# Routing of a mixture of experts: logits ahead of the transposes, transposes around the counts, and wide products between the narrow ones

**Trace summary.** How to read it: one execution, slowest core, us unless ns; L and a number is a source line. 1 busy time by engine, 2 the same in 40 slices (tenths; PEclk the granted TensorE clock), 3 DMA queues, 4 the chain that set the end, 5 groups by cost and what they waited for, 6 DMA issues and landing times.

```text
span 1762.3 us, 26169 instructions
## 1 busy us (share of the span) xinstructions
PE 1653.3 (94%) x10536; PEld 1319.4 (75%) x10536; DVE 993.9 (56%) x1650; ACT 606.0 (34%) x780; POOL 26.8 (2%) x50
## 2 busy tenths in 40 slices
PE   7999999999999999999999999999989788778876
PEld 6999858899988999888989988999954344334433
DVE  7777655677766777865478775788331111111112
ACT  5333344434336333464443334653421000000001
POOL 3000001100000000000000000000000000000000
PEclk9999999999999999999999999999989999999989
DMA  7545442445554554543155445332689999999995
GB/s 278 185 179 180 181 177 73 179 179 183 194 220 160 195 193 179 191 168 145 72 198 194 180 179 215 128 123 74 253 364 421 421 422 422 422 422 422 422 422 223
DMA packets 48375, 415.65 MB, mean 236 GB/s; under 512 B 5520, under 2 KB 5552, under 8 KB 6704
## 3 DMA queue, kind: packets, MB, share of 16 engines
q1 hardware_dynamic: 48240, 414.61, 60.1%
q10 hardware_dynamic: 64, 0.03, 0.0%
HBM read 413.54 MB, written 1.05 MB: 235 GB/s over the span
## 4 chain that ended last, share of the span: by engine, by line
PE 76%; DMA 18%; DVE 3%; ACT 2%; issue 1%; SPq 0%; DVEq 0%; ACTq 0%
PE bank L528 68%; DMA sb_moe_ring<-experts 17%; PE bank L1216 6%; DVE sb_ring_lo L1964 1%; DMA sb_ring<-weights 1%; ACT sb_high L1483 1%; PE bank L706 1%; PE bank L803 0%; DMA sb_h<-xT 0%; SPq L468 0%; DVE sb_gate_r L2025 0%; PE bank L724 0%; DVE sb_x_parts L1993 0%; DVE sb_lnv L2000 0%; ACT sb_x_parts L1494 0%
## 5 line engine op out<-in xcount | busy, mean ns | idle before, releaser
L528 PE MATMUL bank<-sb_x_parts,sb_high 128*128 128x512 f32 (+1 forms) x1792 | 564.5, 372 | 3.1 <-DVE sb_ring_lo L1964 3.0
L528 PE MATMUL bank<-sb_x_parts,sb_ring_lo 128*128 128x256 f32 x1632 | 460.5, 282 | 0.0
L1964 DVE TENSOR_TENSOR sb_ring_lo<-sb_ring,sb_high 128x2304 fp32r<-128x2304 f32 (+4 forms) x184 | 352.7, 1918 | 128.3 <-ACT sb_high L1483 127.5
L528 PEld LDWEIGHTS bank<-sb_x_parts,sb_high 128*128 128x128 f32 x1792 | 323.2, 189 | 63.9 <-DVE sb_ring_lo L1964 4.2
L1483 ACT ACTIVATE sb_high<-sb_ring 128x3072 fp32r<-128x3072 f32 x100 | 275.5, 2755 | 145.5 <-PE bank L528 117.7
L528 PEld LDWEIGHTS bank<-sb_x_parts,sb_ring_lo 128*128 128x128 f32 x1632 | 309.8, 190 | 0.2
L528 PE MATMUL bank<-sb_act_hi,sb_ring_lo 128*128 128x256 f32 x704 | 197.7, 281 | 0.0
L528 PE MATMUL bank<-sb_act_hi,sb_high 128*128 128x256 f32 x680 | 191.3, 281 | 1.0 <-DVE sb_ring_lo L1964 0.5
L528 PE MATMUL bank<-sb_act_lo,sb_high 128*128 128x256 f32 x680 | 190.3, 280 | 0.0
L1216 PE MATMUL bank<-sb_moe_ring,sb_act 128*32 128x512 f32 x512 | 133.5, 670 | 44.2 <-DMA sb_moe_ring<-experts 43.7
L1525 ACT ACTIVATE sb_expg<-sb_gate_r 128x256 f32<-128x256 f32 x88 | 36.8, 418 | 348.5 <-DVE sb_gate_r L2027 348.5
(11 more groups left out here) (384 smaller groups left out, 1927.0 us busy)
## 6 DMA issues: line engine op xcount, KB each, us to landing
sb_ring<-weights SPq DMA_DIRECT2D x133, 1536.0 KB, 6.5
sb_moe_ring<-experts SPq DMA_DIRECT2D x187, 1024.0 KB, 21.3
sb_qk<-experts SPq DMA_DIRECT2D x4, 1024.0 KB, 14.9
sb_h<-xT SPq DMA_DIRECT2D x2, 512.0 KB, 7.0
sb_ring<-weights SPq DMA_DIRECT2D x2, 512.0 KB, 7.8
sb_oT<-experts SPq DMA_DIRECT2D x1, 1024.0 KB, 15.8
sb_pin<-pT SPq DMA_DIRECT2D x1, 512.0 KB, 17.8
outT<-sb_hn SPq DMA_DIRECT2D x1, 512.0 KB, 2.8
```

Of the source, the lines that this page charges most:

```text
L528: ins = nc.tensor.matmul(o, l, r, start=start, stop=stop, skip_group_check=True)
L1964: return V.tensor_tensor(ring_lo[:, n % RING, cols], ring[:, n % RING, cols], high_of(n)[:, cols].bitcast(F32), ALU.subtract)
```

**Starting point.**

| what | value |
|---|---|
| time before, median of 3 runs | 1764.56 us (1763.73 to 1764.81) |
| the profiled execution's own time, its span | 1764.02 us, 1762.3 us |
| TensorE, VectorE, ScalarE busy | 94%, 56%, 34% |
| granted TensorE clock, mean | 0.984 |
| chain that ended last: TensorE, DMA | 76%, 18% |
| of it, DMA sb_moe_ring<-experts | 17% |
| DMA share, 1284 to 1296 us | 0.98 to 1.05 in each 2 us |
| DMA share, 1296-1298, 1298-1300, 1300-1302, 1302-1304 us | 0.72, 0.02, 0.00, 0.41 |
| DMA share and GB/s, 1310 to 1320 us | 1.01, 424 |
| DMA share and GB/s, 1680 to 1700 us | 1.01, 422 |
| TensorE busy, 1680 to 1700 us | 13.38 of 20 us |

**Task.**

```python
x = x + jnp.concatenate([y_a, y_b], axis=-1) @ w_out[l]
h = rms_norm_2(x, ffn_norm_g[l]).reshape(Bsz * S, D)      # 256 x 1024
...
group_logits = (h @ router_group_w).astype(jnp.float32)   # 4 groups
group_idx = jnp.argmax(group_logits, axis=-1)
exp_logits = (h @ router_expert_w)...                     # 32 experts
top_p, top_local = lax.top_k(jax.nn.softmax(exp_logits, axis=-1), TOP_K)
...
xb = h_pad[slot_tok].reshape(n_blocks, MOE_BLOCK, D)      # tokens gathered by expert
a = xblk @ w_gate[e]
b = xblk @ w_up[e]
return (jax.nn.silu(a) * b) @ w_down[e]
```

**Modification.** The logits of a pair of tiles and its transposes become two functions. Only the logits stay between the parts of the mixer's last product; the transposes of pairs 0 and 1 come after all logits, those of pairs 2 and 3 after the counting products. Three products of ones with tiles of `hn` that exist already are added: one of 256 columns before the last logits, one of 512 columns before the token sums and one of 256 after them. Nobody reads their results. The token-major copy of `hn` is handed over in two halves, each with its own semaphore step, and its last bank is 4 in place of 6. The first half of the gather waits for the first step, the second half for the second.

```diff
@@ -320,7 +320,7 @@
 
         def turned_tokens(c, half):
 
-            return B[((0, 2), (1, 6))[c][half]]
+            return B[((0, 2), (1, 4))[c][half]]
 
         def moe_place(place):
 
@@ -1156,18 +1156,20 @@
             pe.wait_ge(mix_ready, 2)
             def route_pair(i):
 
-                pair = (2 * i, 2 * i + 1)
-                for k in pair:
+                for k in (2 * i, 2 * i + 1):
                     normed("ffn_2", k)
                     for c in range(2):
                         mm(B[3][:, c * 36:(c + 1) * 36], hn[:, k, c * P:(c + 1) * P],
                            params[:, COL["w_router"] + k * 36:COL["w_router"] + (k + 1) * 36], k == 0 and c == 0,
                            k == KD - 1, rt_ready if k == KD - 1 and c == 1 else None)
+
+            def turn_pair(i):
+
                 for c in range(2):
-                    for k in pair:
+                    for k in (2 * i, 2 * i + 1):
                         ins = nc.tensor.transpose(turned_tokens(c, i // 2)[:, (k % 4) * P:(k % 4 + 1) * P],
                                                   hn[:, k, c * P:(c + 1) * P], ident[:])
-                if i == 3:
+                if i % 2:
                     ins.then_inc(turn_h, 1)
 
             for s in range(KD, 2 * KD):
@@ -1175,6 +1177,10 @@
                 if s % 2 and s > KD + 1:
                     route_pair((s - KD) // 2 - 1)
             mo[0].end()
+            def keep_clock(bank, tiles):
+
+                mm(bank[:, 0:tiles * T], ones[:], hn[:, 4:4 + tiles, :].rearrange("p a t -> p (a t)"), True, True)
+
             def token_sums(src, start, stop):
 
                 for c in range(2):
@@ -1182,11 +1188,16 @@
                         mm(B[7][:, c:c + 1], src[:, j * T + c * P:j * T + (c + 1) * P], ones[:, 0:1],
                            start and c == 0 and j == 0, stop and j == 1, norm_sum if stop and c and j else None)
 
+            keep_clock(B[1], 1)
+            route_pair(3)
+            turn_pair(0)
+            turn_pair(1)
+            keep_clock(B[5], 2)
             pe.wait_ge(norm_part, LATE["ffn_2"])
             token_sums(h_sq[0], True, False)
-            route_pair(3)
             pe.wait_ge(norm_sq, SQ_AT["ffn_2"] + 4)
             token_sums(h_sq[3], False, True)
+            keep_clock(B[5], 1)
 
             pe.wait_ge(rt_gate, 1)
             chosen = [route[:, c, 320:352] for c in range(2)]
@@ -1195,6 +1206,8 @@
             mm(B[3][:, NE:2 * NE], upper[:], chosen[1], False, True)
             mm(B[3][:, 2 * NE:3 * NE], ones[:], chosen[0], True, False)
             mm(B[3][:, 2 * NE:3 * NE], ones[:], chosen[1], False, True, counted)
+            turn_pair(2)
+            turn_pair(3)
 
             def gather(r, half):
 
@@ -1207,6 +1220,7 @@
             pe.wait_ge(h_tok_in, 1)
             pe.wait_ge(slots_in, 1)
             gather(0, 0)
+            pe.wait_ge(h_tok_in, 2)
             gather(0, 1)
 
             owed_moe = [0]
@@ -1881,12 +1895,12 @@
                     ins = nc.scalar.activation(route[:, c, d0:d0 + n], route[:, c, c0:c0 + n], ACT.Exp, scale=mix_r[:, c:c + 1])
                 ins.then_inc(rt_exp, 1)
 
-            act_e.wait_ge(turn_h, 1)
             for half in range(2):
+                act_e.wait_ge(turn_h, half + 1)
                 for c in range(2):
                     ins = nc.scalar.activation(h_tok[:, c, 512 * half:512 * (half + 1)], turned_tokens(c, half)[:, :], ACT.Copy,
                                                scale=mix_r[:, c:c + 1])
-            ins.then_inc(h_tok_in, 1)
+                ins.then_inc(h_tok_in, 1)
             gate_exps(0)
             gate_exps(1)
 
```

**Estimate beforehand.** Experts' weight transfers set the pace, so routing's savings count up to the 5.7 us DMA gap. At full clock, 2.9 us earlier start plus 2.5 us faster gather, 5.4 us less some edges, gave 1760.0 us, range 1758.2 to 1763.2.

**Effect.** The edit hardly moved the run time (-0.26%).

| | before | changed |
|---|---|---|
| median of 20 runs | 1764.22 us (1761.61 to 1766.83) | 1759.12 us (1756.99 to 1766.05) |
| the profiled execution, its span | 1764.02 us, 1762.3 us | 1757.72 us, 1755.9 us |
| granted clock, mean of the span | 0.984 | 0.993 |
| chain: TensorE, DMA | 76%, 18% | 74%, 19% |

The ratio changed to before is 0.9974, 95% interval 0.9967 to 0.9980, so the change saves 3.5 to 5.8 us, 4.6 by the ratio.

The account below looks back on a forecast made before the run.

Parts of the forecast that it names:

- the weights' transfers set the pace after routing: From about 1303 us to the end: experts' weights set the pace, DMA share 1.01 while TensorE has idle time.
- routing counts up to the stand-still of 5.7 us: Between 1296 and 1304 us: DMA engines stand still 5.7 us, all 17 places full; routing's savings count up to that gap.
- The prediction's terms for the stand-still: DMA engines between 1296 and 1304 us: 1.28 + 0.56 + 2.0 + 1.18, given as together 5.7 us.
- VectorE's choice starts 2.5 us earlier: After the last logits: transposes of 0.47 us leave the chain, logits precede token sums; start 1282.2 instead of 1284.67 us.
- the counting products fall from 2.36 to about 1.2 us: Counts after VectorE's choice: 2.36 us at clock 0.50, about 1.2 at full clock if the wide products hold it.
- the gather starts 2.9 us earlier: Gather after the slots: start near 1289.4 in place of 1292.28 us, the slots waiting for VectorE's norm work.
- the copies no longer whole before it: Before the gather: the copies of 2.42 us no longer stand whole ahead of its start.
- the wait for VectorE's norm work: Between counts and gather: the slots wait for VectorE's norm work, the gather then starting near 1289.4 us.
- the gather falls from 6.25 to 3.77 us at full clock: Gather: 6.25 us, mostly at half clock, against 3.77 for the same 32 products later; 2.5 us faster.
- The sum of this and the earlier start: Routing at full clock: 2.9 us earlier start plus 2.5 us faster gather, 5.4 us less some edges.
- the wide products would hold the clock, the likelier case: TensorE in routing: full clock likelier, not surely; with the clock falling as before, the saving is 2.5 to 3 us.
- the added products cost little, since they run while VectorE works: Added products in routing: some 1.8 us of TensorE at full clock, mostly while VectorE works.

**Why the prediction was right.**

The time fell by 5.1 us between the medians (1764.22 to 1759.12; 4.6 us by the ratio 0.9974), where a fall of 4.56 us to 1760.0 was forecast. The main cause is that routing became 5.37 us shorter (31.26 to 25.89 us, from the first residual addition of the mixer's last product to the first expert product), so that places of the ring came free almost before the transfers of the experts' weights ran dry. Their engines had stood still for 5.7 us and now do so for 0.4.

- **That the weights' transfers set the pace after routing, and that routing counts up to the stand-still of 5.7 us.** Right, and shown most sharply. The prediction's terms for the stand-still, 1.28 + 0.56 + 2.0 + 1.18, make 5.0 and not 5.7; by the shares of 0.72, 0.02, 0.00 and 0.41 the term 1.28 should be 1.96, and then the sum is 5.7. In the profiles of all eight kernels that were run, the distance from the first residual addition of the mixer's last product to the last group of scatter products behind a wait for weights (at 1668.11 us before and 1663.22 changed), less the stand-still of the DMA engines, lies between 394.2 and 394.8 us (before 400.17 - 5.7 = 394.5; changed 394.67 - 0.4 = 394.3; 396.90 - 2.4 = 394.5 with the order alone). With routing cut by 1.53 us more, by leaving out most of the gather's second half and the gates' exponentials, the later stretch gained only 0.49 us, about the 0.4 that were left of the gap. The weights do not set the pace quite to the end: from 1740 us on, the DMA share of the kernel before is 0.01, and the last products of the last experts follow.
- **That VectorE's choice starts 2.5 us earlier.** The mechanism was right, the size was 2.1 us (14.62 us after that residual addition in place of 16.73). The transposes that stood in the chain were two groups of 0.47 us, together 0.94, and by their times (1272.17 and 1276.91 us) those of the first two pairs, not of the last two. The last part of the mixer's product ended 0.8 us earlier and not 0.94, and the logits then waited for ScalarE's scaling of the last tiles.
- **That the counting products fall from 2.36 to about 1.2 us.** They took 1.29.
- **That the gather starts 2.9 us earlier, with the copies no longer whole before it.** It starts 3.12 us earlier (21.22 us after that residual addition in place of 24.34). That this is so near is in part luck: two sizes were off against each other. VectorE's choice started 0.4 us later than forecast, but from there to the gather it took 6.60 us and not 7.2, since the wait for VectorE's norm work, for which the forecast leaves about 0.8 us beside the choice, the counts and the slots, came to nearly nothing (the counts end at 1288.56 us, the first operation on the slots starts at 1288.63). With one handover of the copies in place of two, routing was 0.91 us longer, so this part is worth that much.
- **That the gather falls from 6.25 to 3.77 us at full clock.** It took 3.82. The sum of this and the earlier start, 5.4 us, was measured as 5.37.
- **That the wide products would hold the clock, the likelier case.** In the trace it came so, but not by the wide products alone. In the old order the same three products did not hold the clock to the counts: TensorE then waited 2.32 us for VectorE's choice, the clock fell in that wait, the gather took 6.24 us, and the time was 1.0006 of before (0.9997 to 1.0015). The order without them brought 2.3 us (ratio 0.9987), with counts, late transposes and half of the gather at clock 0.50. Routing gained 3.07 us from the order, lost 0.46 by the products alone, and gained 5.37 from both. The order moves transposes and sums into the time in which VectorE chooses, and so shortens that wait. With the two earlier wide products left out, TensorE's wait before the counts was 0.99 us, the clock fell at about 1290.1 us, and the gather took 5.38 us; with all three the wait was 0.15 us and the clock stayed. That both parts are needed is shown by the traces, and for the order by the timed runs too; for the wide products the timed ratios with them, 0.9974 (0.9967 to 0.9980), and without them, 0.9987 (0.9978 to 0.9996), still overlap a little. That it is the length of that one wait which decides is not shown. With one handover of the copies TensorE waited 1.36 us before the gather, and the clock stayed at 1.00, while in the kernel before it fell at about 1283.7 us, with TensorE busy 1.00, 1.00, 0.83 and 1.00 of the four microseconds from 1280.
- **That the added products cost little, since they run while VectorE works.** Right in the new order: the choice starts 14.62 us after the residual addition with them and without them. In the old order they delayed it by 0.47 us.

What stays open is how often the clock holds. Each kernel has one trace. With the old order and TensorE's wait filled by three products of 512 columns, the trace shows full clock and a routing of 28.99 us, 2.3 us shorter than before, but its 11 timed runs gave 1.0001 of before (0.9992 to 1.0010). The mean clock of the span is known for each run (0.987 to 0.990, median 0.988, against a median of 0.987 before), but it takes in the experts' phase, where the clock changes too (mean 0.87 from 1560 to 1600 us in the trace of the kernel before), and so does not settle it. With the new order and only the last wide product, the trace is 4.15 us shorter than before in the later stretch, and the timed runs gained 2.3 us (0.7 to 4.1). The Trainium skill ("TensorE: Matmul & The Clock Gate", section "What's actually happening") says that the chip looks at activity in windows that run freely and do not start with the kernel, so that the moment of a change differs between executions. By that rule one trace need not stand for the timed runs; no run here shows the clock of the others in this stretch. For the changed kernel the timed gain of 3.5 to 5.8 us agrees with its trace, in which the later stretch is 5.50 us shorter. But its profiled execution was the second fastest of the 20, and its mean clock, 0.993, is the highest of them (0.985 to 0.993), so it is not shown that the clock holds in each.

**What to carry to other kernels.**

When a short serial phase stands before a phase that streams weights, look first at whether the transfers run dry in it: here that stand-still was what the serial phase could give back, and no more. Products without use did not keep TensorE's clock here where a wait of 2.32 us was left behind them, and did where it was 0.15; so first order the work so that what nobody waits for fills TensorE's waits (here transposes and sums beside VectorE's choice), then add wide products to what is still open, and look at the clock in the trace, since the length of one wait does not foretell it. Two parts of such a change have to be tried together as well as apart, since here the order shortened routing by 3.07 us, the wide products alone lengthened it by 0.46, and both shortened it by 5.37. And a trace is one execution: where it promises a gain, time several runs.

**What the runs showed of the hardware that was not expected.**

- The clock can fall in the middle of work. In the kernel before it fell at about 1283.7 us, with TensorE busy 1.00, 1.00, 0.83 and 1.00 of the four microseconds from 1280, from 1282.3 us up to the fall with products of one and of 36 columns only. With only the last wide product added to the new order, TensorE was busy 0.26 of the microsecond from 1287, then 1.00 and 0.95 of the two after it at granted clock 1.00, and only then, at about 1290.1 us, the clock went to 0.50, until 1293.5 us.
- It can also stay up over a wait. With one handover of the copies TensorE did nothing in the microsecond from 1289 us, in a wait of 1.36 us, and the granted clock was 1.00 there and after; in the old order with the wait for VectorE's choice filled, it stayed at 1.00 over a wait of 1.88 us.
- The closing part of the span, from the last group of scatter products behind a wait for weights (1668.11 us before, 1663.22 changed) to the end, has the same code in all eight kernels. It took 92.6 to 92.7 us in four profiles, in which one group of 32 late expert products took 5.62 us, and 93.7 to 94.3 us in the other four, in which the same group took 6.94 to 7.32. That is 1.1 to 1.7 us by the moments at which the clock changes near the end, and may be part of the 9 us between the fastest and the slowest of the changed kernel's 20 runs, which no trace shows.
